# Decay tables fetched at the mixer's start, another order of beginning, and cross output weights in slabs of two tiles

**Profile.** One profiled execution on the slowest core, in us unless ns is written; L12 is line 12 of the kernel. 1 busy time (PEld: TensorE's weight loads), 2 busy tenths in 40 slices (PEclk: granted clock), 3 DMA queues, 4 the chain that ended last, 5 costly groups with the idle time before them and its releaser, 6 DMA issues. The chain is left out here.

```text
span 1646.6 us, 29353 instructions
## 1 busy us (share of the span) xinstructions
PE 1535.7 (93%) x11701; PEld 1467.5 (89%) x11701; DVE 991.9 (60%) x1779; ACT 818.4 (50%) x1488; POOL 396.3 (24%) x392
## 2 busy tenths in 40 slices
PE   5888999888989999999988899999999998899999
PEld 5777988778879999998877799999999997799999
DVE  5767646776657665547544365655556555766653
ACT  4646546556556444434544354444544445564442
POOL 2543314533313221211112142211222120142200
PEclk8999999999999999989998899999999999999999
DMA  6323635323525555543333265555555554255564
GB/s 208 115 95 99 200 102 161 128 97 109 180 78 179 171 176 168 180 134 127 103 101 107 81 191 173 175 170 177 179 172 174 174 175 139 78 180 184 188 188 132
DMA packets 73943, 244.74 MB, mean 149 GB/s; under 512 B 9168, under 2 KB 12496, under 8 KB 73808
## 3 DMA queue, kind: packets, MB, share of 16 engines
q1 hardware_dynamic: 73808, 242.87, 46.9%
HBM read 241.79 MB, written 1.05 MB: 147 GB/s over the span
## 5 line engine op out<-in xcount | busy, mean ns | idle before, releaser
L1447 PE MATMUL bank<-xa_hi,w_hi 128*128 128x272 f32 (+1 forms) x2136 | 628.9, 294 | 17.0 <-DVE w_lo L1718 14.3
L1718 DVE TENSOR_TENSOR w_lo<-w_raw,w_hi 128x1024 fp32r<-128x1024 f32 (+2 forms) x472 | 577.8, 1229 | 94.3 <-ACT w_hi L1593 93.8
L1449 PE MATMUL bank<-xa_hi,w_lo 128*128 128x272 f32 (+1 forms) x2136 | 618.3, 289 | 0.0
L1448 PE MATMUL bank<-xa_lo,w_hi 128*128 128x272 f32 (+1 forms) x2136 | 617.8, 289 | 0.0
L1593 ACT ACTIVATE w_hi<-w_raw 128x1024 fp32r<-128x1024 f32 (+2 forms) x472 | 470.6, 1003 | 139.8 <-PE bank L1449 118.6
L1447 PEld LDWEIGHTS bank<-xa_hi,w_hi 128*128 128x128 f32 x2136 | 409.9, 192 | 28.2 <-DVE w_lo L1718 16.2
L1448 PEld LDWEIGHTS bank<-xa_lo,w_hi 128*128 128x128 f32 x2136 | 409.4, 192 | 0.7
L1449 PEld LDWEIGHTS bank<-xa_hi,w_lo 128*128 128x128 f32 x2136 | 409.4, 192 | 0.0
L1447 PE MATMUL bank<-ffn_hi,w_hi 128*128 128x272 f32 (+1 forms) x704 | 201.7, 287 | 0.0
L1448 PE MATMUL bank<-ffn_lo,w_hi 128*128 128x272 f32 (+1 forms) x704 | 201.3, 286 | 0.0
L1449 PE MATMUL bank<-ffn_hi,w_lo 128*128 128x272 f32 (+1 forms) x704 | 200.9, 285 | 0.0
(11 more groups left out here) (314 smaller groups left out, 2030.3 us busy)
## 6 DMA issues: line engine op xcount, KB each, us to landing
w_raw<-in_ffn_in SPq DMA_DIRECT2D x176, 512.0 KB, 3.6
w_raw<-in_ffn_out SPq DMA_DIRECT2D x64, 512.0 KB, 3.5
w_raw<-in_w_in SPq DMA_DIRECT2D x48, 512.0 KB, 3.5
w_raw<-in_ev_in SPq DMA_DIRECT2D x41, 512.0 KB, 3.5
w_raw<-in_ffn_out SPq DMA_DIRECT2D x32, 384.0 KB, 4.0
w_raw<-in_w_out SPq DMA_DIRECT2D x16, 512.0 KB, 4.0
w_raw<-in_od_in SPq DMA_DIRECT2D x10, 512.0 KB, 3.8
w_raw<-in_w_xk SPq DMA_DIRECT2D x8, 512.0 KB, 3.4
```

The lines of the kernel that those rows point to most:

```text
L1447: eng.matmul(o, w_h, a_h, start=first, stop=False)
L1448: eng.matmul(o, w_h, a_l, start=False, stop=False)
L1449: return eng.matmul(o, w_l, a_h, start=False, stop=last)
L1718: eng.tensor_tensor(st.dst, st.src, st.hi.bitcast(F32), ALU.subtract).then_inc(S["lo"], 1)
```

**Timings so far.**

| quantity | before |
|---|---|
| median of 3 runs | 1647.35 us (1647.11 to 1653.21) |
| profiled execution, its own time | 1648.42 us |
| its span | 1646.6 us |
| mean granted TensorE clock | 0.97 |
| TensorE matmuls, busy | 1535.7 us (93%), 11701 |
| TensorE weight loads, busy | 1467.5 us (89%) |
| VectorE, busy | 991.9 us (60%) |
| ScalarE, busy | 818.4 us (50%) |
| GpSimd, busy | 396.3 us (24%) |
| HBM read | 241.79 MB, 147 GB/s |

**Reference program.**

```python
def first_block(...):
    h = x
    for l in range(DEPTH):
        hn = rms_norm(h, attn_norm_g[l])
        h = h + hybrid_mixer(hn, rope64, rope32, w_in[l], w_out[l], ...)
        h = h + memory_cross_attention(rms_norm(h, xattn_norm_g[l]), rms_norm(mem, mem_norm_g[l]),
                                       w_xq[l], w_xkv[l], w_xo[l])
    return rms_norm(h, final_norm_g)

def second_block(x, ...):
    h = concatenate([meta_tokens, x])
    for layer in range(DEPTH):
        h = h + 0.5 * swiglu(rms_norm_2(h, ffn1_norm[layer]), ...)
        h = h + (even_mixer if layer == 0 else odd_mixer)(rms_norm_2(h, mix_norm[layer]), ...)
        h = h + 0.5 * swiglu(rms_norm_2(h, ffn2_norm[layer]), ...)
    return h[:, N_META:]
```

**Modification.** Decay tables of the even mixer's retention heads: the first four are fetched when the mixer begins and the later ones when their buffers come free, before when each unit started. The beginning: the positions load earlier, the angles of the rotary tables are computed after three tiles instead of around the third, half of them on GpSimd, the stick-breaking tiles come earlier, and the memory's feeds come after three units. The cross output's weights are packed two tiles to a slab, and five tiles are begun ahead of the last head instead of three. Beside these: a step's products with the high weights come first and wait for the high part alone; a feed is one ScalarE and one VectorE operation; a head's output is split from PSUM; sums of squares are listed one step later; two first tiles are begun ahead of the last chunk in more places.

```diff
-FIRST_TILES = [("sb", 0), ("sb_v", 0), ("moba", 0), ("moba_v", 0), ("sb", 1), ("moba", 1), ...
+FIRST_TILES = [("sb", 0), ("sb_v", 0), ("sb", 1), ("moba", 0), ("moba_v", 0), ("moba", 1), ...
-            tiles_plan(ins["w_xo"][l], range(8), 512)
+            weights.extend((ins["w_xo"][l, t], SLAB) for t in range(4))
-                converted[i] = lo.done
+                converted[i] = hi.done, lo.done
+        def paired_tiles(src, c0, n, count, order, cut):
+            slabs = []
+            def part(m, chunks, first, last, free):
+                if m // 2 == len(slabs):
+                    slabs.append(slab(SLAB))
+                i, wh, wl, there = slabs[m // 2]
+                half = slice(m % 2 * SLAB // 2, (m % 2 + 1) * SLAB // 2)
+                return add("mm", o=held[m][1][:, 0:n], wh=wh[:, half], wl=wl[:, half], cols=chunks, there=there, ...).done
+            held = []
+            for m in range(count):
+                held.append(psum.take())
+                part(m, order[:cut], True, False, held[m][2])
+            for m in range(KC):
+                if m < count:
+                    mark = part(m, order[cut:], False, True, [])
+                else:
+                    held.append(psum.take())
+                    mark = part(m, order, True, True, held[m][2])
...
-            s, y, free = whole.take()
-            st = add("feed", y=y[:, 0:n], src=h[:, k, c0:c0 + n] if src is None else src, gain=gain, ...)
-            split(y[:, 0:n], st.done, dst, k, c0, n, s, urgent)
+            st = add("feed", src=h[:, k, c0:c0 + n] if src is None else src, gain=gain, hi=dst.hi[:, k, c0:c0 + n],
+                     lo=dst.lo[:, k, c0:c0 + n], ready=flat(ready), free=flat(dst.free), top=sig("fed_hi"), done=sig("fed"))
...
+            norm.by = "added_v"
             for k in range(KC):
-                feed(k, "attn0", xa, C0, N, x_loaded[k], urgent=(k % 2 == 0))
-                if k in (3, 7):
+                feed(k, "attn0", xa, C0, N, x_loaded[k])
+                if k in (1, 7):
                     convert()
...
+                by = ("angle_v", "angle_g")[i // 2]
...
-                for _ in run_on(tiles[:2], x, 2):
-                    pass
+                in_hand.extend(weight_tiles(x, KC, C0, N, 2, list(range(KC)), KC - 1))
+                ends = [t(x) for t in tiles[:3]]
...
                 if l == 0:
-                    rope_angle(0)
-                    rope_angle(1)
-                for _ in run_on(tiles[2:3], x):
-                    pass
-                if l == 0:
-                    rope_angle(2)
-                    rope_angle(3)
-                    rope_tables()
+                    for i in range(4):
+                        rope_angle(i)
-                units = ([feed_memory(l, mem_loaded, mem_fed)] + breaking[0] + moba[0] + breaking[1] + moba[1] + ...
+                units = (breaking[0] + breaking[1] + moba[0] + [feed_memory(l, mem_loaded, mem_fed)] + moba[1] + ...
-                weave(units, chain(run_on(tiles[3:], x), run_on(keys, xm)), active=FIRST_ACTIVE, rate=1.1)
+                if l == 0:
+                    for _ in run_on(tiles[3:5], x):
+                        pass
+                    rope_tables()
+                weave(units, chain(run_on(tiles[3 if l else 5:], x), run_on(keys, xm)), active=FIRST_ACTIVE, rate=1.1)
...
-                                  [tu.done, r_xv], mix[:, hd, :])
+                                  [tu.done, r_xv], x, hd)
-                    split(mix[:, hd, :], mx.done, x, hd, C0, N, None, urgent=hd % 2 == 1)
-                together = (3, list(range(X_H)), 3)
+                together = (5, list(range(X_H)), 3)
...
+                def fetch_decay(t):
+                    decs = [decay.take() for _ in range(2)]
+                    decays[t] = decs, [load(dec[:, :], ins["decay"][:, hd * 432:(hd + 1) * 432], f"decay{di}",
+                                            [dfree, h_ready[KC - 1]]) for hd, (di, dec, dfree) in zip((2 * t, 2 * t + 1), decs)]
+                for t in range(2):
+                    fetch_decay(t)
                 def retention_unit(t):
-                    while not (decay.open(2) and psum.open(2) and probs.open(2)):
+                    while not (psum.open(2) and probs.open(2)):
                         yield True
-                    loads = [load(dec[:, :], ins["decay"][:, hd * 432:(hd + 1) * 432], f"decay{di}", [dfree, tm]) ...
+                    decs, loads = decays.pop(t)
...
                 if st.kind == "mm":
-                    w.wait_ge(st.there, *st.free)
+                    top, low = st.there
+                    w.wait_ge(top, *st.free)
                     for j, (a_hi, a_lo, ready) in enumerate(st.chunks):
                         w.wait_ge(*ready)
                         c = slice(st.cols[j] * P, (st.cols[j] + 1) * P)
-                        mm = three_products(...)
+                        eng.matmul(st.o, st.wh[:, c], a_hi, start=st.first and j == 0, stop=False)
+                        eng.matmul(st.o, st.wh[:, c], a_lo, start=False, stop=False)
+                    w.wait_ge(low)
+                    for j, (a_hi, _, _) in enumerate(st.chunks):
+                        c = slice(st.cols[j] * P, (st.cols[j] + 1) * P)
+                        mm = eng.matmul(st.o, st.wl[:, c], a_hi, start=False, stop=st.last and j == len(st.chunks) - 1)
                     mm.then_inc(S["slab"], 1)
```

More of the change, by code:

```diff
@@ L237, in program @@
         w_lo = [sb(f"w_lo{i}", [P, SLAB], FR) for i in range(NPART)]
-        squares = Ring([sb(f"square{i}", [P, TOK]) for i in range(3)])
+        squares = Ring([sb(f"square{i}", [P, TOK]) for i in range(5)])
         whole = Ring([sb(f"whole{i}", [P, TOK]) for i in range(3)])
@@ L398, in weight_tiles @@
             return out
+        def paired_tiles(src, c0, n, count, order, cut):
[5 more added lines that the diff above has]
+                half = slice(m % 2 * SLAB // 2, (m % 2 + 1) * SLAB // 2)
+                return add("mm", o=held[m][1][:, 0:n], wh=wh[:, half], wl=wl[:, half], cols=chunks, there=there, free=flat(free),
+                           first=first, last=last, chunks=[src.at(j, c0, n) for j in chunks], done=sig("slab")).done
+            held = []
[8 more added lines that the diff above has]
+                    mark = part(m, order, True, True, held[m][2])
+                if m % 2:
+                    slab_done(slabs[m // 2][0], mark)
+                src.free = [mark]
+                yield held[m][0], held[m][1], mark
         def weight_tiles_by_slab(src, k, c0, n, count):
@@ L463, in square, with add_last @@
                     return
+                self.add_last()
                 s, sq, free = squares.take()
[L465 to L468, removed]
+                st = add("square", src=src, dst=sq[:, 0:n], gain=1.0, ready=flat(ready), free=flat(free), done=sig("square"))
+                self.last_square = s, sq[:, 0:n], st.done, self.total[:, 0:n], self.by
+            last_square, by = None, "added"
+            def add_last(self):
+                if self.last_square:
+                    s, sq, squared, total, by = self.last_square
+                    self.added = add("sum", by=by, total=total, sq=sq, squared=squared, before=self.added, done=sig(by)).done
+                    squares.free[s] = [self.added]
+                    self.last_square = None
             def finish(self, width):
+                self.add_last()
                 n = self.n
@@ L556, in add_to_h @@
                 if feeds is not None:
-                    feed(m, feeds[0], feeds[1], norm.c0, norm.n, h_ready[m], urgent=(m == KC - 1))
+                    feed(m, feeds[0], feeds[1], norm.c0, norm.n, h_ready[m])
                 settle()
@@ L560, in add_to_h @@
                     norm.square(h[:, m, norm.c0:norm.c0 + norm.n], h_ready[m])
+                if aside is not None and m == KC // 2:
+                    aside()
                 if joint is not None:
@@ L639, in head_turn, with head_mix, pair_unit @@
             return s, pt, st
-        def head_mix(mixes, n, ready, dst):
+        def head_mix(mixes, n, ready, dst, k=None):
             b, o, free = psum.take()
-            st = add("head_mix", mixes=mixes, o=o, n=n, ready=flat(ready), free=flat(free), mixed=sig("mixed"), dst=dst,
-                     done=sig("mix_copied"))
+            st = add("head_mix", mixes=mixes, o=o, n=n, ready=flat(ready), free=flat(free), mixed=sig("mixed"), dst=dst)
+            if k is None:
+                st["parts"], st["done"] = None, sig("mix_copied")
+            else:
+                c = slice(META, META + n)
+                st["parts"], st["dfree"], st["top"] = (dst.hi[:, k, c], dst.lo[:, k, c]), flat(dst.free), sig("mix_hi")
+                st["done"] = sig("mix_lo")
+                dst.ready[k] = [st.done]
             psum.free[b] = [st.done]
             return st
```

(106 more changed lines are left out.)

105 lines of the change are left out of this document (53 added, 52 removed).

**After the run.** The kernel now needs 1.5% less time.

The changed kernel takes 1627.93 us in the median of 4 runs (1620.18 to 1630.13), the kernel before 1650.28 us beside it (1647.11 to 1655.12). The ratio is 0.9849 with a 95% interval of 0.9818 to 0.9881: about 22 us less. The profiled execution took 1630.13 us, with a span of 1628.3 us and a mean granted clock of 0.97, so the two profiles differ by 18.3 us.

What follows compares the result with a forecast made beforehand. TensorE was taken to bound the kernel, with matmuls busy for 1535.7 of 1646.6 us and about 111 us idle. The terms 12 + 8 + 6 + 3 = 29 us off 1647 gave 1618 us, range 1596 to 1640.

Steps and rivals of the forecast that it cites:

- the opening: Start of the first layer: high-part products first, shorter feeds, earlier first-slab conversion and moved rotary angles take 12 us off.
- the decay tables: Even mixer: tables fetched at the mixer's start leave the chain of the 11.3 us wait for decayed scores, 8 us off.
- the cross outputs: Cross attention of both layers: five cross tiles instead of three, and the heads' shorter copies, take 6 us off.
- the clock: Whole kernel: fewer gaps also mean fewer half-speed stretches of TensorE, 3 us more off.
- The way to a slower time: First layer's attention tail: heads run behind weight tiles, an 11.6 us gap returns, rest gains nothing: 1659 us; slower 0.06.

**Why the prediction was right in direction and off in its parts.**

The prediction was 1618 us, in a range of 1596 to 1640, with 29 us off as the sum of four terms: 12 for the opening, 8 for the decay tables, 6 for the cross outputs and 3 for the clock. The time was 1627.93 us, 22 us off (ratio 0.9849, 0.9818 to 0.9881). That the sum came within 10 us of it is luck: the decay tables with the clock behind them brought 17 to 19 us where 8 and 3 had been set, and the 18 us for the opening and the cross outputs shrank to about 4. The failed steps are the sizes of all four terms and the reasoning on the cross outputs.

**The main cause is the early fetch of the decay tables, and its term was mis-sized: 8 us predicted, 17 to 19 us measured.** Put alone into the kernel before, the early fetch took it from 1651.66 to 1634.65 us (0.9891, 0.9857 to 0.9925). With it alone undone, the changed kernel took 1647.35 us, 19 us over its own 1627.93 us and 0.9973 (0.9951 to 0.9995) of the kernel before: all other edits together are worth about 4 us, by the interval 1 to 8. The mechanism is the order of the fetch queue: with each table asked for when its heads start, the third pair stood behind nine weight fetches, each waiting for a buffer, and then took 3.78 us to land; in four such waits VectorE sat idle for 17.3 us. The Trainium skill, in "DMA: Bandwidth & Descriptors", section "Rules for kernel authors", says to issue a transfer early and wait for it late. This trace agrees: with the early fetch alone the third pair of tables was issued at 765.03 us instead of 870.17 us in the kernel before, and VectorE no longer sat idle for any of the transfers. In the even mixer TensorE's idle time fell by 9.31 us, close to the 8 predicted; what the term left out is the clock behind those waits.

**The clock's term belonged to that one.** The prediction set 3 us aside for half-speed stretches everywhere. In the even mixer alone the same 1700 matmuls took 240.65 us at a granted clock of 0.90 before and 233.23 us at 0.93 after: 7.42 us, beside 9.31 us of idle time taken away. Behind a wait for a table the products took 0.23 us instead of 0.13 us for a while, the 1.2 GHz level instead of the 2.4 GHz one, so the waits cost nearly twice their length (9.31 and 7.42 us against 9.31). The Trainium skill's page "TensorE: Matmul & The Clock Gate", section "Terms", puts the cost of throttled time at that time multiplied by the share of the clock withheld. By that rule, with the two mean clocks, 0.10 x 264.97 less 0.07 x 248.24 gives an estimate of 9 us; the rows' 7.42 us bear it out roughly, the means being rounded. Elsewhere fewer gaps did not mean fewer half-speed stretches: the granted clock went from 0.97 to 0.95 in the first mixer, though it held 9.28 us less idle time, and from 0.98 to 0.96 in the second, and the mean over the whole span is 0.97 in both profiles. Part of this may be scatter, as the first mixer's clock was 0.95 in the kernel with the early fetch alone too, whose first mixer is that of before.

**The opening's term of 12 us was too large: about 3 us stayed at the end of the first mixer, and nothing at the end of the first stack.** From 12 to 36 us the matmuls' busy time did rise, from 17.55 to 22.99 us. But the next 12 us hold 8.14 us of matmul instead of 11.97, among other things by a wait of 2.78 us for the keys of a head. With the old order put back they hold 8.45 us, so the new order does not explain it. At the end of the first mixer 3.29 us are left, since 9.28 us less idle time stand against 5.99 us more busy time, part of it matmuls that before ran in the next stage (1279 against 1256) and part a clock of 0.95 instead of 0.97. The second layer takes this back: its mixer and cross attention took 240.56 us against 237.14 before, and no run shows why. With the old order put back the kernel took 1623.1 us (0.9831, 0.9801 to 0.9861): the order and the angles on GpSimd carried none of the gain that the times show. With both weight parts awaited again it took 1629.47 us (0.9864, 0.9826 to 0.9902), so the earlier products carried nothing that shows either: the first product waits 9.16 us for its high part in any case. With the old feeds (VectorE scales, ScalarE rounds, GpSimd subtracts) the first stage was 4.51 us longer; that points to the shorter feeds, in one profile, and is not settled by the times (1631.78 us, 0.9878, 0.9832 to 0.9925). The step that failed is to add up waits by what ended them, as if each would vanish with its releaser. Over the whole span the waits for weights' low parts fell by 31.8 us, from 34.3 to 2.5, but TensorE's idle time (span less matmuls) only by 13.1 us, from 110.9 to 97.8, and 9.31 us of that lie in the even mixer: behind the low part stood the high part, 11.7 us of new waits, and others.

**The cross outputs' term of 6 us did not come.** The two cross attentions took 56.02 and 59.16 us, against 56.00 and 60.11 before. The prediction gave no row for this term, and more tiles begun ahead pay only where TensorE's matmuls end the stage. What ends it here is the chain of eight additions, feeds and squares on VectorE and ScalarE: behind the first addition VectorE waits for ScalarE but no longer for TensorE. The first addition came 3.39 and 4.68 us sooner in its stage than before, and the chain took back 3.40 and 3.73 us: from first to last addition it spread over 12.19 and 16.33 us before and 15.59 and 20.06 us after. Five tiles begun ahead do not shorten it: with three, the spreads were 15.60 and 20.04 us and the chain even began 3.45 and 2.11 us sooner, though the time, 1624.34 us (0.9839, 0.9809 to 0.9868), cannot be told from the whole change's. The changed feed stretched the chain, since VectorE waits 0.58 us for ScalarE between an addition and its low part: with the old feed the spreads were 12.10 and 15.88 us. TensorE, done with its cross matmuls, meanwhile waits for the low parts of activations, 5.7 us behind the first cross output and 6.5 us behind the second.

The way to a slower time that the prediction named, heads falling behind their weight tiles in the first layer, did not come; the first mixer kept a small gain, and it was the second layer that became longer. Open is how the remaining 4 us divide among the other edits: their intervals overlap, and the heads' split from PSUM, the packed slabs, the later sums of squares and the first tiles begun ahead ran in no experiment alone.

**What to carry to other kernels.**

Small tables that a late stage needs belong at the head of the stage's fetches: in a queue that issues in order, a small transfer waits for every buffer that the large ones before it wait for, here nine. Price a wait of TensorE with the matmuls behind it, not by its own length alone, by looking at their granted clock. Before starting more matmuls ahead, look whether the stage ends by them or by the chain that takes their results. A round trip to another engine within that chain lengthens it, here by 3.4 and 3.7 us over eight chunks.

**What the runs showed of the hardware.**

Idle stretches behind which the clock fell were short. In the even mixer of the kernel before, TensorE waited 2.61 us for decayed scores until 875.50 us, between dense matmuls, and the granted clock from 875 to 881 us was 0.50; with 9.31 us of such waits gone the stage's mean clock rose from 0.90 to 0.93. Not each did it: behind a wait of 2.18 us that ended at 766.23 us the clock stayed at 1.00 from 767 to 776 us.

Runs of one kernel spread by up to 0.9%, and their mean clocks with them: the fastest and the slowest of 13 runs of the kernel before, 1642.36 and 1657.13 us, had 0.975 and 0.964. So edits worth 2 or 3 us could not be told apart here.
